# The final scaling behind the experts: earlier fetches, stores in pieces, ungated gathers, half of the scaling on ScalarE and GpSimd

## The edit

The residual is loaded into the up-weight buffers, which are free once the last unit's up phase is over, and the gain row at the start of the expert stage; both count on a semaphore `x_back` of their own, for which only VectorE waits in the combine stage. In every unit the result is stored in three column pieces (columns 0 to 511, 512 to 767, 768 to 1023), each as soon as its blocks are turned back. The combine stage has eight pairs of gather buffers in place of four, and its 16 gathers wait for nothing. For tiles 0 to 3 the scaling is two instructions, one on ScalarE (times the inverse root) and one on GpSimd (times the gain, behind the gathers in its program); tiles 4 to 7 stay on VectorE. Output stores are issued in the order 0, 4, 1, 5, 2, 6, 3, 7.

```diff
@@ -2937,7 +2937,7 @@
 WIDTHS = (16, 17, 18, 19, 20, 22, 24, 28, 32)
-def expert_stage(nc, g, I, A):
+def expert_stage(nc, g, I, A, x, grow):
     NB_UP, NB_DN = E_FF // 256, D // P
     xg = A.at(0, 4, D)
@@ -2965,6 +2965,7 @@
         @block.sync
         def _(sp):
             n = units(sp)
+            sp.dma_start(grow, rows(I["final_norm_g_2"])).then_inc(g.x_back, 16)
             with sp.Fori(0, n) as u:
                 e = sp.value_load(g.table[0:1, 0, ds(u, 1)], min_val=0, max_val=NE - 1)
@@ -2985,6 +2986,9 @@
                         sp.wait_ge(dn_done, u * NB_DN + i * 2 + (b + 1))
                         load_dn(i * 2 + b, b)
+            sp.wait_ge(up_done, n * (2 * NB_UP) + 3)
+            sp.dma_start(x, g.x_dram.rearrange("(t p) d -> p t d", p=P)).then_inc(g.x_back, 16)
         @block.gpsimd
         def _(pool):
             n = units(pool)
@@ -3020,7 +3024,7 @@
                 dve.wait_ge(y_turned, u * NB_DN + (k + 1))
                 if k == 0:
-                    dve.wait_ge(y_out, u * 16 + 16)
+                    dve.wait_ge(y_out, u * 48 + 16)
                 nc.vector.tensor_copy(yg[:, :, k * P:(k + 1) * P], g.ps[:, 6 + k % 2, :].rearrange("p (b n) -> p b n", b=4)).then_inc(yg_ready, 1)
             for b in range(8):
@@ -3055,14 +3059,20 @@
                         act.wait_ge(up_done, u * EF_T + i * 2 + (b + 4))
                         act.wait_ge(hidden, u * EF_T + i * 2 + (b + 1))
                         nc.scalar.activation(sg[:, b, :], g.ps[:, 2 * b, :], ACT.Silu).then_inc(silu, 1)
-                with act.Fori(0, NB_DN // 2) as i:
-                    for b in range(2):
-                        act.wait_ge(dn_done, u * NB_DN + i * 2 + (b + 3))
-                        nc.scalar.activation(yt[:, ds(i * 2 + b, 1), :].rearrange("p a t -> p (a t)"), g.ps[:, 4 + b, :], ACT.Copy).then_inc(yt_ready, 1)
-                act.wait_ge(yg_ready, u * NB_DN + (NB_DN + 2))
-                act.dma_start(g.y_dram.rearrange("(u b p) d -> p u b d", b=4, p=P)[:, ds(u, 1), :, :].rearrange("p u b d -> p (u b) d"), yg).then_inc(y_out, 16)
-            act.wait_ge(y_out, n * 16 + 16)
+                def store(k0, k1):
+                    act.wait_ge(yg_ready, u * NB_DN + (k1 + 2))
+                    act.dma_start(g.y_dram.rearrange("(u b p) d -> p u b d", b=4, p=P)[:, ds(u, 1), :, k0 * P:k1 * P].rearrange("p u b d -> p (u b) d"), yg[:, :, k0 * P:k1 * P]).then_inc(y_out, 16)
+                for k in range(NB_DN):
+                    act.wait_ge(dn_done, u * NB_DN + (k + 3))
+                    nc.scalar.activation(yt[:, k, :], g.ps[:, 4 + k % 2, :], ACT.Copy).then_inc(yt_ready, 1)
+                    if k == 5:
+                        store(0, 4)
+                    if k == 7:
+                        store(4, 6)
+                store(6, 8)
+            act.wait_ge(y_out, n * 48 + 16)
             nc.scalar.activation(g.mark[:, 2:3], g.ones[:, 0:1], ACT.Copy)
@@ -3148,51 +3158,56 @@
             pe.nop()
-def combine_stage(nc, g, I, out, A):
-    x = A.at(0, NT, D)
-    y = [A.at(8192 + 2048 * i, 2, D) for i in range(4)]
-    grow = A.at(16384, D)
-    junk = A.at(17408, D)
-    res = A.at(18432, NT, D)
+def combine_stage(nc, g, out, A, x, grow):
+    y = [A.at(2048 * t, 2, D) for t in range(NT)]
+    res, junk = A.at(16384, NT, D), A.at(24576, D)
     ss, sq, rs = g.small.at(0, NT), g.small.at(16, NT), g.small.at(32, NT)
-    with stage(nc, "comb", "x", "y0", "y1", "y2", "y3", "sum", "root", "res", "out") as (block, x_in, y0, y1, y2, y3, summed, root, ready, stored):
-        y_in = (y0, y1, y2, y3)
+    BESIDE = NT // 2
+    names = [f"y{t}" for t in range(NT)]
+    with stage(nc, "comb", *names, "sum", "root", "inv", "turned", "res_a", "res_b", "out") as (block, y0, y1, y2, y3, y4, y5, y6, y7, summed, root, inverse, scaled_x, ready_a, ready_b, stored):
+        y_in = (y0, y1, y2, y3, y4, y5, y6, y7)
         @block.sync
         def _(sp):
-            sp.dma_start(x, g.x_dram.rearrange("(t p) d -> p t d", p=P)).then_inc(x_in, 16)
-            sp.dma_start(grow, rows(I["final_norm_g_2"])).then_inc(x_in, 16)
-            for t in range(NT):
-                sp.wait_ge(ready, t + 1)
+            def store(t):
                 sp.dma_start(out[0, t * P:(t + 1) * P, :], res[:, t, :]).then_inc(stored, 16)
+            for i in range(BESIDE):
+                sp.wait_ge(ready_a, i + 1)
+                store(i)
+                sp.wait_ge(ready_b, i + 1)
+                store(BESIDE + i)
             sp.wait_ge(stored, 16 * NT)
         @block.gpsimd
         def _(pool):
             for t in range(NT):
-                if t >= 4:
-                    pool.wait_ge(summed, t - 3)
                 for a in range(2):
-                    nc.gpsimd.indirect_dma_start(y[t % 4][:, a, :], None, g.y_dram, bass.IndirectOffsetOnAxis(ap=g.pos[:, t, a:a + 1], axis=0),
-                                                 bounds_check=SLOTS - 1, oob_is_err=False).then_inc(y_in[t % 4], 16)
+                    nc.gpsimd.indirect_dma_start(y[t][:, a, :], None, g.y_dram, bass.IndirectOffsetOnAxis(ap=g.pos[:, t, a:a + 1], axis=0),
+                                                 bounds_check=SLOTS - 1, oob_is_err=False).then_inc(y_in[t], 16)
+            for t in range(BESIDE):
+                pool.wait_ge(scaled_x, t + 1)
+                nc.gpsimd.tensor_tensor(res[:, t, :], res[:, t, :], grow, ALU.mult).then_inc(ready_a, 1)
         @block.vector
         def _(dve):
-            dve.wait_ge(x_in, 32)
+            dve.wait_ge(g.x_back, 32)
             def add(t):
-                dve.wait_ge(y_in[t % 4], 32 * (t // 4 + 1))
-                nc.vector.scalar_tensor_tensor(x[:, t], y[t % 4][:, 0, :], g.gk[:, t, 0:1], x[:, t], ALU.mult, ALU.add)
+                dve.wait_ge(y_in[t], 32)
+                nc.vector.scalar_tensor_tensor(x[:, t], y[t][:, 0, :], g.gk[:, t, 0:1], x[:, t], ALU.mult, ALU.add)
                 dve.drain()
-                nc.vector.scalar_tensor_tensor(x[:, t], y[t % 4][:, 1, :], g.gk[:, t, 1:2], x[:, t], ALU.mult, ALU.add).then_inc(summed, 1)
+                nc.vector.scalar_tensor_tensor(x[:, t], y[t][:, 1, :], g.gk[:, t, 1:2], x[:, t], ALU.mult, ALU.add).then_inc(summed, 1)
             def scale(t):
                 dve.wait_ge(root, t + 1)
-                nc.vector.reciprocal(rs[:, t:t + 1], sq[:, t:t + 1])
-                dve.drain()
-                nc.vector.scalar_tensor_tensor(res[:, t, :], x[:, t], rs[:, t:t + 1], grow, ALU.mult, ALU.mult).then_inc(ready, 1)
+                nc.vector.reciprocal(rs[:, t:t + 1], sq[:, t:t + 1]).then_inc(inverse, 1)
+                if t >= BESIDE:
+                    dve.drain()
+                    nc.vector.scalar_tensor_tensor(res[:, t, :], x[:, t], rs[:, t:t + 1], grow, ALU.mult, ALU.mult).then_inc(ready_b, 1)
             add(0)
             for t in range(NT):
@@ -3202,20 +3217,26 @@
         @block.scalar
         def _(act):
+            def scale(t):
+                act.wait_ge(inverse, t + 1)
+                nc.scalar.activation(res[:, t, :], x[:, t], ACT.Copy, scale=rs[:, t:t + 1]).then_inc(scaled_x, 1)
             for t in range(NT):
                 act.wait_ge(summed, t + 1)
                 nc.scalar.activation(junk, x[:, t], ACT.Square, accum_out=ss[:, t:t + 1])
                 act.drain()
                 nc.scalar.activation(sq[:, t:t + 1], ss[:, t:t + 1], ACT.Sqrt, scale=1.0 / D, bias=g.eps[:, 0:1]).then_inc(root, 1)
+                if 1 <= t <= BESIDE:
+                    scale(t - 1)
 def experts(nc, g, I, out):
     A = g.arena
     g.scratch = Arena_at(A, 32768)
     router_stage(nc, g, I)
-    expert_stage(nc, g, I, A)
-    combine_stage(nc, g, I, out, A)
+    x, grow = A.at(30720, NT, D), A.at(48128, D)
+    expert_stage(nc, g, I, A, x, grow)
+    combine_stage(nc, g, out, A, x, grow)
...
+        g.x_back = nc.alloc_semaphore("x_back")
```

## The program it belongs to

```python
def moe_swiglu(h, w_router, w_gate, w_up, w_down):
    ...
    xs = xt[order // TOP_K]
    hid = (jax.nn.silu(lax.ragged_dot(xs, w_gate, group_sizes))
           * lax.ragged_dot(xs, w_up, group_sizes))
    ys = lax.ragged_dot(hid, w_down, group_sizes)
    y = jnp.zeros_like(ys).at[order].set(ys).reshape(b * t, TOP_K, d)
    out = jnp.einsum('nk,nkd->nd', gates.astype(y.dtype), y)
    ...
            h = h + moe_swiglu(rms_norm(h, norm_ffn_g[l]), moe_router[e], moe_w_gate[e],
                               moe_w_up[e], moe_w_down[e])
    return rms_norm(h, final_norm_g)
```

## The kernel as it stood

| what | value |
|---|---|
| time, median of three (lowest to highest) | 5894.0 us (5893.64 to 5900.15) |
| the profiled execution: its own time / its span | 5897.11 us / 5895.4 us |
| TensorE busy over the span | 5602.6 us, 95% |
| last unit's store of 2048 KB: issued at / us from issue to landing | 5828.23 us / 7.2 |
| first instruction of the combine stage (SyncE issues the load of `x`) | 5836.44 us |
| first addition on VectorE | 5859.08 us |
| last scaling on VectorE ends | 5891.73 us |
| store of a 512 KB tile of the output, median from issue to landing | 4.6 us |
| 1792 KB of down weights near the end, median from issue to landing | 8.0 us |

### One profiled run, no edit

How to read it: one execution, slowest core, us unless ns; L and a number is a source line. 1 busy time by engine, 2 the same in 40 slices (tenths; PEclk the granted TensorE clock), 3 DMA queues, 4 the chain that set the end, 5 groups by cost and what they waited for, 6 DMA issues and landing times. The chain is left out here.

```text
span 5895.4 us, 55271 instructions
## 1 busy us (share of the span) xinstructions
PE 5602.6 (95%) x22275; PEld 3830.7 (65%) x22275; DVE 1213.2 (21%) x2260; ACT 1038.5 (18%) x1822; POOL 77.4 (1%) x94
## 2 busy tenths in 40 slices
PE   8989999998999999999997699999999999999995
PEld 4445544454444488445665588888888888888884
DVE  3334413343000001214553101010101010101112
ACT  3511202232000000412442010101010101111111
POOL 0000000000000000000000100000000000000001
PEclk9999999999999999999997899999999999999997
DMA  4160123211111111432210345455545454454545
GB/s 182 41 235 33 33 71 129 72 36 41 36 36 43 28 45 66 131 121 82 76 65 26 129 137 174 141 160 159 154 142 162 142 147 162 137 173 137 165 142 189
DMA packets 667698, 645.17 MB, mean 109 GB/s; under 512 B 17460, under 2 KB 602163, under 8 KB 665523
## 3 DMA queue, kind: packets, MB, share of 16 engines
q1 hardware_dynamic: 654896, 599.30, 32.7%
q0 software_dynamic: 8288, 27.29, 1.3%
q10 hardware_dynamic: 4386, 16.82, 0.7%
HBM read 544.77 MB, written 98.60 MB: 109 GB/s over the span
## 5 line engine op out<-in xcount | busy, mean ns | idle before, releaser
L3104 PE MATMUL psum<-arena 128*128 128x272 f32 x7168 | 1646.5, 393 | 6.5 <-DVE arena L3016 3.3
L3104 PEld LDWEIGHTS psum<-arena 128*128 128x128 f32 x7168 | 1362.4, 190 | 289.0 <-issue 8.4
L3119 PE MATMUL psum<-arena 128*128 128x272 f32 x3584 | 831.9, 392 | 0.0
L3119 PEld LDWEIGHTS psum<-arena 128*128 128x128 f32 x3584 | 676.6, 190 | 136.0
L1282 PE MATMUL psum<-arena 128*128 128x512 f32 x1408 | 607.2, 594 | 5.3 <-DMA arena<-in_ffn_w_up 5.3
L1282 PEld LDWEIGHTS psum<-arena 128*128 128x128 f32 x1408 | 268.5, 191 | 343.4 <-issue 343.4
L3037 DVE TENSOR_TENSOR arena<-arena,psum 128x512 f32 x224 | 154.0, 687 | 1503.9 <-ACT arena L3057 1503.9
L1301 PE MATMUL psum<-arena 128*128 128x256 f32 x1408 | 305.1, 379 | 0.0
L1566 PE MATMUL psum<-arena 128*128 128x512 f32 (+1 forms) x680 | 300.0, 600 | 1.8 <-DMA arena<-in_ab_w_in 1.8
L3057 ACT ACT_TABLE_LOAD x112 | 143.7, 1283 | 860.1 <-PE psum L3104 860.1
L1301 PEld LDWEIGHTS psum<-arena 128*128 128x128 f32 x1408 | 267.1, 190 | 36.5 <-issue 0.5
(11 more groups left out here) (415 smaller groups left out, 4440.7 us busy)
## 6 DMA issues: line engine op xcount, KB each, us to landing
arena<-in_moe_w_gate SPq DMA_DIRECT2D x112, 1024.0 KB
arena<-in_moe_w_up SPq DMA_DIRECT2D x112, 1024.0 KB
arena<-in_moe_w_down SPq DMA_DIRECT2D x64, 1792.0 KB, 8.2
y_dram<-zeros SPq DMA_DIRECT2D x1, 22528.0 KB, 68.5
arena<-in_c_w_in SPq DMA_DIRECT2D x8, 2048.0 KB, 10.3
y_dram<-arena ACTq DMA_DIRECT2D x8, 2048.0 KB, 6.6
arena<-in_ab_w_in SPq DMA_DIRECT2D x7, 2048.0 KB, 7.8
z_dram<-arena SPq DMA_DIRECT2D x52, 256.0 KB, 2.2
```

The costliest lines, as they stand in the source:

```text
L3104: last = nc.tensor.matmul(g.ps[:, 2 * f + a, 0:N], wup[b][:, k, a * 256 + f * P:a * 256 + (f + 1) * P], xt[:, k, 0:N], start=(k == 0), sto ...
L3119: last = nc.tensor.matmul(g.ps[:, 4 + b, 0:N], wdn[b][:, k, :], hid[:, k, 0:N], start=(k == 0), stop=(k == EF_T - 1))
```

## On the chip

About level: a run takes 0.24% less time than it did.

The changed kernel took 5884.4 us (median of 16 runs, 5875.4 to 5886.8) against 5898.3 us for the kernel before (16 runs, 5888.2 to 5903.0). The ratio is 0.9976 with a 95% interval of 0.9969 to 0.9984. Of 5898.3 us that is a gain of 14 us, between 9 and 18. The forecast was 23 us, and 5884.4 us lies above its range of 5865 to 5880 us.

A forecast was written before the change was run, and what follows sets the result against it. TensorE was taken to bound the whole program, with the change acting almost only on the serial chain behind its last matmul. 4 + 16 + 4.5, or 24 us, less 1 us for transfers meeting, gave 5871 us, between 5865 and 5880.

The forecast's parts named there:

- The last store: End of the expert stage: only a quarter is left to store after it, put at 3 us, so 4 us go.
- The residual off the path: Before the first addition: VectorE's 22.2 us wait gives way to 6 us for the first gathers; 16 us go.
- No harm in the units: In the expert units: little changes; the last down weights keep 6 us of slack against the 1 MB piece stored beside them.
- Half of the scaling off VectorE: Combine stage: four tiles without scaling cost about 2.85 us each in place of 3.99 us; 4.5 us go.
- the 1 us taken off for transfers meeting each other: Combine stage: gathers and output stores meet at the DMA engines, which takes 1 us off the gain.
- The forecast's way to a slower kernel: All eight units: pieces compete with down weights, 5 us wait each, 40 us back, 5911 us; slower by over 0.2%: 0.02.

## Review

### Why the forecast missed by some 9 us

**The last store.** The forecast said that with only a quarter of the last unit left to store, about 4 us go. Measured from VectorE's last copy to the end of that store: 8.07 us became 4.76 us, so 3.3 us. Right but for 0.7 us.

**The residual off the path.** It said that the 22.2 us wait for the residual and the gain row turns into some 6 us for the first pair of gathers, 16 us less. Measured from the end of the expert stage's last store to the first addition: 23.63 us became 8.39 us, 15.2 us less. Right but for 0.8 us. This is the main cause of the measured outcome, a faster kernel, and of it the early load of the residual is the larger part: put back alone, in a kernel with all scaling on VectorE, it lengthened the end by 12.0 us (49.7 to 61.7 us), and in the changed kernel itself by 8.9 us (55.7 to 64.6 us). The end is here the stretch from VectorE's last copy in the expert stage to the end of the span, 68.0 us in the kernel before.

**No harm in the units.** It said that storing each unit's result in pieces and loading the residual behind the last weights delay no down weights. The last down block began without a wait. From 3350 us on, which takes in the stores of all eight units, none of TensorE's waits is over 0.5 us in either trace, and they sum up to 6 to 7 us in each. Right.

**Half of the scaling off VectorE: the step that failed.** The forecast counted the four scalings that leave VectorE as 4.5 us gained, and let GpSimd's four multiplications run "unseen" as long as they took no more than 3 us each. They took 2.34 us each, within what was allowed, but they were not unseen: while they ran, one addition of VectorE, which reads two tensors in SBUF, took 10.72 us in place of 1.28 us. From the first addition to the end the changed kernel needs 42.5 us, the kernel before 36.3 us, 6.2 us more where 4.5 us less were forecast. The runs pin this on the multiplications: with them left out the longest addition was 1.30 us and the end 7.9 us shorter; with twice as many the end was 7.3 us longer; with memsets in their place VectorE ran at full pace. With all scaling back on VectorE, and the rest of the change kept, the end was 6.0 us shorter and the time 5878.4 us, against 5884.4 us (medians of separate sets of runs).

The 6.2 us are made up of more than the hold of 9.4 us. VectorE also waited 1.4 us for gathers behind its first addition: the forecast had GpSimd issue a pair of them in 2.6 us, just ahead of a tile on VectorE without scaling, and in the trace such a tile took 2.6 to 2.7 us while single gathers took up to 1.52 us. The order of the stores, told below, added 0.8 us. On the other side VectorE's shorter program saved 5.2 us, where 4.5 us were forecast, and a wait of 0.3 us for ScalarE's first square root is gone.

The sum of what was measured is 3.3 + 15.2 - 6.2 = 12.3 us, the whole difference of the two traces in this stretch. Against 23 us forecast, the stretch misses 10.7 us (the medians of the times, 14 us, miss 9). This one step is off by 4.5 + 6.2 = 10.7 us. The two others gave 1.5 us less than forecast, which the 1 us taken off for transfers meeting each other and the rounding of 24.5 to 24 us happen to cover. The forecast time of 5871 us is missed by 13.4 us; the other 4.3 us are the kernel before, whose median was 5894.0 us in three runs and 5898.3 us in sixteen. The forecast's way to a slower kernel, units that wait for weights, did not occur.

The Trainium skill has the rule that was needed. Its page "SBUF — State Buffer", section "Who interferes with whom", says: "A DVE instruction with two SBUF inputs contends with a GpSimd instruction that reads SBUF, not with one that only writes it" (DVE is VectorE). The traces agree with what it says of GpSimd: 10.72 us for an addition beside multiplications, 1.28 us beside memsets. No run here has a long VectorE instruction with one input beside a multiplication. Applied ahead, the rule would have put the four multiplications on VectorE's chain and given a loss in place of a gain for this part: with the hold of 9.4 us measured here on top of the forecast of 5871 us, 5880 us. The same page, section "SBUF: two separate sides", says that whichever instruction starts first keeps the shared ports while the other one blocks; by the recorded starts the trace differs, as the addition that was held is recorded 0.39 us ahead of the first multiplication (5849.59 against 5849.98 us).

**The order of the stores, not forecast.** SyncE stores tiles in the order 0, 4, 1, 5, 2, 6, 3, 7, so tile 3, long ready, stands in its program behind tile 6, and three stores of 512 KB are issued at the end (at 5871.15, 5871.54 and 5872.82 us) and not two. In the five kernels with this order the step from the last scaling to the end was 4.4 to 4.6 us; in the three that store in the order of tiles it was 3.6 to 3.7 us. That is 0.8 us of the 6.2 us.

### What to carry to other kernels

Moving work to an idle engine is free only if the two engines do not block each other at SBUF: ask of each pair of instructions that will run at once what tensors in SBUF they read, not only whether the moved work fits in time. An instruction that is recorded at eight times its usual duration beside back-to-back work of another engine may be such a meeting, and leaving that work out is a quick proof. In a serial tail the gains are in transfers that could have been started earlier: 12 us for one moved load here, against 3 us for splitting the store and a loss for sharing the arithmetic.

### What the runs showed of the hardware

- Twice an addition of VectorE, recorded as starting some 0.4 us ahead of the first of several multiplications of GpSimd in a row, was held until the last of them was through: by four for 9.4 us (starts 5849.59 and 5849.98 us), and by two for 4.9 us in the run with doubled multiplications, where a drain followed the second (5855.37 and 5855.80 us).
- In all other meetings the engines took turns, one instruction each. A VectorE instruction that started while a multiplication was running took 3.1 to 3.4 us in place of 1.28 us, also where two multiplications stood back to back with nothing between them, so a drain is not what makes the engines alternate. Twice VectorE's addition was ahead here too, by 0.06 us (5868.57 against 5868.63 us, residual loaded late) and by 0.30 us (5861.60 against 5861.90 us, doubled multiplications); it ran at its usual pace and the multiplication took 3.42 and 3.20 us. Why VectorE is held through a whole row in one case and goes first in the other is open.
- GpSimd's gathers ran beside VectorE's additions with little harm on either side: additions stayed at 1.26 to 1.30 us, and most gathers at 1.0 to 1.1 us, the others at up to 2.03 us.
- ScalarE's scaling of 128x1024 took 1.13 us, its squaring 1.06 us, and neither changed while GpSimd multiplied (5850.53 us in the changed kernel; 5862.92 us with doubled multiplications).
